# Changes to a two-layer encoder trunk: norm sums by token, routing from unscaled tokens, two gating parts on VectorE, and the output matrix of layer 0 loaded later

## The edit

It has five parts. (1) `ada` items 10 and 11 are summed on VectorE. (2) In the load order `out` 0 and 1 stand behind `ada` 10, `glu` and `ada` 11, and wait for the last product of the state-space outputs (`c_done`) where they waited for the last of its inputs (`vw_ready`). (3) In norms 1 to 4 the sum of squares is made by token (`token_sum`, one column of 128 tokens), the root and the reciprocal run on 128x2, and two small products bring the result back to rows (`rstd_rows`). (4) In the routing, `x` is turned and multiplied with a router scaled by the norm's gain before the norm is known; root, gain and shift are applied behind. (5) The final norm is scaled in part by ScalarE, and the output leaves in four transfers.

```diff
-           ("ada", 8), ("ada", 9), ("out", 0), ("out", 1), ("ada", 10), "glu", ("ada", 11), ("ada", 12), ("ffn", 0), ("ffn", 1),
+           ("ada", 8), ("ada", 9), ("ada", 10), "glu", ("ada", 11), ("out", 0), ("out", 1), ("ada", 12), ("ffn", 0), ("ffn", 1),
-_SLOTS = [0, 1, 2, 4, 1, 2, 0, 2, 1, 1, 1, 0, 1, 3, 4, 2, 0, 1, 2, 5, 6, 1, 0, 3, 4] + [(5, 6, 0, 3, 4, 2, 1)[j % 7] for j in range(3, 33)]
+_SLOTS = [0, 1, 2, 4, 1, 2, 0, 2, 1, 1, 1, 0, 1, 2, 0, 1, 3, 4, 2, 5, 6, 1, 0, 3, 4] + [(5, 6, 0, 3, 4, 2, 1)[j % 7] for j in range(3, 33)]
...
-        ON_VECTOR = (18, 19, 20, 21)
+        ON_VECTOR = (10, 11, 18, 19, 20, 21)
+        LATE_BANK = {20: 5, 21: 5, 22: 0, 23: 5}
+        TOKEN_BANKS = (2, 3, 6, 7)
...
                 if name in (("out", 0), ("out", 1)):
-                    eng.wait_ge(vw_ready, QUADS)
+                    eng.wait_ge(c_done, QUADS)
...
-            eng.wait_ge(h_dve, KD // 2 * (N_NORM + 1))
-            eng.dma_start(out, h[:, :, :]).then_inc(stored, 16)
-            eng.wait_ge(stored, 16)
+            for i, k in enumerate((6, 0, 2, 4)):
+                eng.wait_ge(h_dve, KD // 2 * applied_norms(N_NORM) + i + 1)
+                eng.dma_start(out[:, k:k + 2, :], h[:, k:k + 2, :]).then_inc(stored, 16)
+            eng.wait_ge(stored, 16 * (KD // 2))
...
+                if n:
+                    eng.activation(tok_std, bank[SS_BANK[n]][:, 16:18], ACT.Sqrt, bias=kp("eps"), scale=1.0 / D).then_inc(var_ready, 1)
+                    return
...
+            def gain_final(k):
+                eng.activation(x_gained[:, k, :], x[:, k, :], ACT.Copy, scale=kp("g_fin")[:, k:k + 1]).then_inc(h_act, 1)
...
-            copy_row(10)
-            copy_row(11)
...
+                    eng.activation(tok_hi[:, i % 2, cut], bank[TOKEN_BANKS[i]][:, :], ACT.Copy, scale=tok_rstd[:, i % 2:i % 2 + 1])
+                    eng.activation(h_tok[:, i % 2, cut], bank[TOKEN_BANKS[i]][:, :], ACT.Copy, scale=tok_rstd[:, i % 2:i % 2 + 1])\
+                        .then_inc(tok_act, 1)
...
-                norm_apply(n, final)
+                eng.reciprocal(tok_rstd, tok_std).then_inc(rstd_ready, 1)
+                eng.wait_ge(rows_of_rstd, n if n < 3 else n - 1)
+                if final:
+                    norm_final()
+                else:
+                    norm_apply(n)
+
+            def rstd_of(n):
+                return rstd[:, :] if n == 0 else bank[SS_BANK[n]][:, T:2 * T]
+
+            def norm_final():
+
+                for k in (7, 6):
+                    ins = eng.scalar_tensor_tensor(h[:, k, :], x[:, k, :], kp("g_fin")[:, k:k + 1], rstd_of(4), ALU.mult, ALU.mult)
+                ins.then_inc(h_dve, 1)
+                for c in range(3):
+                    eng.wait_ge(h_act, KD // 2 * 3 + 2 * c + 2)
+                    k = slice(2 * c, 2 * c + 2)
+                    eng.tensor_tensor(h[:, k, :], x_gained[:, k, :], rstd_of(4).unsqueeze(1).to_broadcast([P, 2, T]), ALU.mult)\
+                        .then_inc(h_dve, 1)
...
             states(3)
             norm_v()
             take_columns(8)
+            weigh(10)
             take_columns(9)
             make_gain(1).then_inc(mod_ready, 1)
+            gating()
             take_columns(10)
-            gating()
-            take_columns(11)
+            weigh(11, 0, 6)
 
             eng.wait_ge(glu_ready, 2)
             for i in range(2):
                 eng.wait_ge(sig_ready, i + 1)
                 eng.tensor_tensor(ab[:, 4 + 2 * i:6 + 2 * i, :], ab[:, 4 + 2 * i:6 + 2 * i, :],
                                   ub[:, 2 * i:2 * i + 2].rearrange("p a b c -> p a (b c)"), ALU.mult).then_inc(ab_ready, 1)
+            weigh(11, 6)
+            take_columns(11)
...
+                eng.wait_ge(pd_s, 16)
+                link(eng.tensor_tensor(router_shift, router, mod[:, 72:80].unsqueeze(2).to_broadcast([P, KD, E_N]), ALU.mult))
+                eng.tensor_reduce(shift_sum, router_shift.rearrange("p k e -> p e k"), AX.X, ALU.add).then_inc(router_ready, 1)
+                eng.wait_ge(mod_ready, 4)
+                eng.tensor_tensor(router_gain, router, gain[:, 3, :].unsqueeze(2).to_broadcast([P, KD, E_N]), ALU.mult)\
+                    .then_inc(router_ready, 1)
+                eng.wait_ge(shift_mm, 1)
+                link(eng.tensor_copy(shift_logit, bank[5][:, 0:E_N]))
...
+                for i in range(TT):
+                    ins = eng.scalar_tensor_tensor(logit[:, i, :], bank[4][:, i * E_N:(i + 1) * E_N], tok_rstd[:, i:i + 1], shift_logit,
+                                                   ALU.mult, ALU.add)
+                link(ins)
...
+            def token_sum(n, start=0, end=KD):
+
+                for k in range(start, end):
+                    if k % 2 == 0 or k > 6:
+                        eng.wait_ge(sq_ready, KD * n + k + (2 if k < 6 else 1))
+                    for i in range(TT):
+                        ins = eng.matmul(bank[SS_BANK[n]][:, 16 + i:17 + i], sq_of(n)[:, k, i * P:(i + 1) * P], ones[:, 0:1],
+                                         start=k == 0 and i == 0, stop=k == KD - 1, skip_group_check=True)
+                if end == KD:
+                    ins.then_inc(ss_ready, 1)
+
+            def rstd_rows(n):
+
+                eng.wait_ge(rstd_ready, n + 1)
+                for i in range(TT):
+                    ins = eng.matmul(bank[SS_BANK[n]][:, T + i * P:T + (i + 1) * P], tok_rstd[:, i:i + 1].to_broadcast([P, P]), ident,
+                                     start=True, stop=True, skip_group_check=True)
+                ins.then_inc(rows_of_rstd, 1)
+
+            def token_turn(start, end):
+
+                for k in range(start, end):
+                    for i in range(TT):
+                        ins = eng.transpose(bank[TOKEN_BANKS[2 * (k // 4) + i]][:, (k % 4) * P:(k % 4 + 1) * P],
+                                            x[:, k, i * P:(i + 1) * P], ident)
+                if end % 4 == 0:
+                    ins.then_inc(tok_mm, 1)
+
+            def token_logits(start, end):
+
+                for k in range(start, end):
+                    for i in range(TT):
+                        ins = eng.matmul(bank[SS_BANK[3]][:, i * E_N:(i + 1) * E_N], x[:, k, i * P:(i + 1) * P], router_gain[:, k, :],
+                                         start=False, stop=k == KD - 1, skip_group_check=True)
+                if end == KD:
+                    ins.then_inc(logit_mm, 1)
...
-            ada(10)
...
-            ada_turn(10)
-            ada(11)
+            ada_columns(10)
...
-            ada_turn(11)
...
-            project_item(("out", 0), ab, OUT_BANKS[0:2], 4, lambda pair: None)
-            project_item(("out", 1), ab, OUT_BANKS[2:4], 8, lambda pair: norm_sum(1, 4 * pair, 4 * pair + (2 if pair else 4)))
-            norm_sum(1, 6)
-            ada(12)
+            project_item(("out", 0), ab, OUT_BANKS[0:2], 4, lambda pair: None if pair else ada_columns(11))
+            project_item(("out", 1), ab, OUT_BANKS[2:4], 8, lambda pair: token_sum(1, 4 * pair, 4 * pair + (2 if pair else 4)))
+            token_sum(1, 6)
+            ada(12, 0, 3)
+            rstd_rows(1)
+            ada(12, 3)
...
-                norm_sum(2)
-                ada(16)
+                token_sum(2)
+                ada(16, 0, 3)
+                rstd_rows(2)
+                ada(16, 3)
...
-                        norm_sum(3, 0, 4)
-                    else:
-                        norm_sum(3, 4, 6)
-
-                project_item(("wo", 1), att, WO_BANKS[2:4], KD + 8, between)
-                norm_sum(3, 6)
+                        token_sum(3, 0, 4)
+                        token_turn(0, 4)
+
+                def halfway():
+                    token_sum(3, 4, 6)
+                    token_turn(4, 6)
+                    eng.wait_ge(router_ready, 1)
+                    eng.matmul(bank[5][:, 0:E_N], ones[:, :], shift_sum, start=True, stop=True).then_inc(shift_mm, 1)
+                    eng.wait_ge(router_ready, 2)
+                    token_logits(0, 6)
+
+                project_item(("wo", 1), att, WO_BANKS[2:4], KD + 8, between, halfway)
+                for k in (6, 7):
+                    eng.wait_ge(x_updated, KD * 2 + k + 1)
+                    token_logits(k, k + 1)
+                    token_sum(3, k, k + 1)
+                token_turn(6, 8)
...
-                norm_sum(4)
+                token_sum(4)
+                rstd_rows(4)
```

More of the change, by code:

```diff
@@ L252, in trunk @@
         pick = ph.cut(TT, UNITS * SUB)
-        diag = sq[:, 0:4, :].rearrange("p a (b c) -> p a b c", b=TT)
-        rt = ph.cut(9, TT, E_N)
-        logit, is1, key, one1, rest, one2, taken, place, mine = (rt[:, i] for i in range(9))
+        rt = ph.cut(8, TT, E_N)
+        logit, is1, key, rest, one1, one2, taken, place = (rt[:, i] for i in range(8))
+        both = rt[:, 4:6]
+        mine = ph.cut(2, TT, E_N)
+        router_gain, router_shift = (var[:, 64 * i:64 * i + 64].rearrange("p (k e) -> p k e", k=KD) for i in range(2))
```

(146 more changed lines are left out.)

16 lines of the change are left out of this document (7 added, 9 removed).

## What the kernel has to compute

```python
c_act = silu(c)
for layer in range(2):
    sh_m, sc_m, g_m, sh_f, sc_f, g_f = split(c_act @ ada_w[layer] + ada_b[layer], 6)   # 6 x 1024
    h = rmsnorm(x, norm_mix_g[layer]) * (1 + sc_m) + sh_m
    y = ab_mixer(h, ...) if layer == 0 else mla_mixer(h, ...)   # ab_mixer ends in concat(a_out, b_out) @ w_out
    x = x + g_m * y
    h = rmsnorm(x, norm_ffn_g[layer]) * (1 + sc_f) + sh_f
    y = (silu(h @ w1) * (h @ w3)) @ w2 if layer == 0 else moe(h, ...)
    x = x + g_f * y
return rmsnorm(x, final_g)
# moe: logits = h @ w_router (8 experts), top 2, softmax of the two; each expert is a SwiGLU of inner width 3584
# ab_mixer: half gated MLP over chunks of 128 tokens; half an S5 state space whose output y becomes y * sigmoid(y @ w_glu)
```

## Baseline

| What | Before |
|---|---|
| Time, median of three runs | 1434.56 us |
| Time of the profiled execution, and its span | 1436.93 us, 1435.1 us |
| Mean granted TensorE clock | 0.978 |
| Busy: TensorE, VectorE, ScalarE | 1324.4, 461.4, 314.4 us |
| Share of the chain that ended last: TensorE, DMA | 69%, 19% |
| DMA rate in the slices of the experts | up to 430 GB/s |
| 64 matmul records of an `ada` item, straight after work, and after an idle time | 1.88 us, 3.41 us |
| First expert matmul begins at | 582.44 us |
| Last instruction of the final norm ends at, and the span | 1430.57 us, 1435.1 us |

### Its profile

The page is one execution under the profiler, slowest core; times in us unless marked ns, Lnnn a source line. Parts: engine busy times, 40 slices in busy tenths (PEclk is TensorE's granted clock), DMA queues, the critical chain, the costliest instruction groups (busy, mean ns, idle before and its releaser), DMA issues.

```text
span 1435.1 us, 25303 instructions
## 1 busy us (share of the span) xinstructions
PE 1324.4 (92%) x9512; PEld 732.1 (51%) x9513; DVE 461.4 (32%) x873; ACT 314.4 (22%) x544; POOL 89.9 (6%) x117
## 2 busy tenths in 40 slices
PE   5989899999999997998999998998998998899895
PEld 4876789999988586432333322332332332233234
DVE  4996346555446526333120110110110111011016
ACT  4652235333221313310111010110110111011014
POOL 0151000000000001200000000000000000000000
PEclk8989899999999997999999999999999999999998
DMA  9544857443484408699999999999999999999980
GB/s 398 212 177 172 358 217 291 185 184 123 160 315 159 192 1 348 250 427 427 402 428 430 381 428 427 411 430 429 412 430 429 428 413 429 427 414 430 427 365 30
DMA packets 33117, 466.38 MB, mean 325 GB/s; under 512 B 3680, under 2 KB 3808, under 8 KB 4256
## 3 DMA queue, kind: packets, MB, share of 16 engines
q1 hardware_dynamic: 32832, 464.56, 78.0%
q0 software_dynamic: 224, 0.94, 0.2%
HBM read 464.44 MB, written 1.05 MB: 324 GB/s over the span
## 4 chain that ended last, share of the span: by engine, by line
PE 69%; DMA 19%; DVE 3%; issue 2%; ACT 1%; SPq 0%; POOL 0%; DVEq 0%; PEldq 0%; ACTq 0%
PE psum L1962 23%; DMA ring<-in_moe 18%; PE psum L2027 10%; PE psum L1695 9%; PE psum L1724 4%; PE psum L1976 3%; PE psum L1783 2%; PE psum L1757 1%; PE psum L1666 1%; PE psum L1457 1%; PE psum L2020 1%; DMA ring<-in_pre 1%; PE psum L2041 1%; PE psum L1937 1%; PE psum L1595 1%
## 5 line engine op out<-in xcount | busy, mean ns | idle before, releaser
L1962 PE MATMUL psum<-ring 128*64 128x512 f32 x2016 | 449.7, 595 | 32.8 <-DMA ring<-in_moe 28.0
L1962 PEld LDWEIGHTS psum<-ring 128*64 128x64 f32 x2016 | 138.9, 137 | 315.0 <-issue 314.8
L1371 DVE TENSOR_TENSOR arena<-arena,psum 128x256 f32<-128x256 f32 x77 | 32.4, 421 | 494.0 <-ACT arena L830 491.8
L830 ACT ACTIVATE arena<-psum 128x256 f32<-128x256 f32 x77 | 29.6, 384 | 535.6 <-PE psum L1962 424.0
L1377 DVE TENSOR_TENSOR arena<-arena,psum 128x512 f32 x77 | 53.0, 688 | 217.2 <-PE psum L2027 198.5
L1695 PE MATMUL psum<-sq_r,arena_r 128*128 128x256 f32 x352 | 99.2, 282 | 1.5 <-PE psum L1724 1.5
L1695 PE MATMUL psum<-sq_r,ring_r 128*128 128x256 f32 x352 | 98.6, 280 | 0.0
L1695 PE MATMUL psum<-h_r,arena_r 128*128 128x256 f32 x352 | 98.5, 280 | 0.0
L1126 DVE TENSOR_TENSOR ring_r<-ring,arena_r 128x1024 fp32r<-128x1024 f32 x66 | 77.1, 1221 | 56.3 <-ACT arena_r L734 56.3
L515 POOL COPY ring<-arena 128x512 f32 x77 | 46.2, 616 | 759.1 <-PE psum L1962 641.3
L2027 PE MATMUL psum<-ring,arena 128*64 128x512 f32 x336 | 80.5, 600 | 6.2 <-DMA ring<-in_moe 6.2
(11 more groups left out here) (344 smaller groups left out, 1466.7 us busy)
## 6 DMA issues: line engine op xcount, KB each, us to landing
ring<-in_moe SPq DMA_DIRECT2D x168, 2048.0 KB, 19.3
ring<-in_pre SPq DMA_DIRECT2D x48, 2048.0 KB, 12.6
ring<-in_pre SPq DMA_DIRECT2D x5, 1024.0 KB, 5.5
ring<-in_pre SPq DMA_DIRECT2D x1, 1536.0 KB, 13.0
arena<-in_pa SPq DMA_DIRECT2D x1, 1154.0 KB, 5.5
x<-in_x SPq DMA_DIRECT2D x1, 1024.0 KB, 7.5
out<-h SPq DMA_DIRECT2D x1, 1024.0 KB, 3.9
ring<-in_pre SPq DMA_DIRECT2D x1, 768.0 KB, 9.7
```

The costliest lines, as they stand in the source:

```text
L830: eng.activation(by_tile(act_e[:, s, :]), up_part(side, s, 0), ACT.Silu).then_inc(e_silu, 1)
L1371: eng.tensor_tensor(by_tile(act_e[:, s, :]), by_tile(act_e[:, s, :]), up_part(side, s, 1), ALU.mult)\
L1962: ins = eng.matmul(bank[UP_BANK[side][s]][64 * j:64 * j + 64, :], hg_now[:, side, s, 4 * h + k, :], w[:, k, j, :], start=h == 0 and k == 0 ...
```

## Forecast, written ahead of the run

Loads were taken to bind layer 0's output product and the experts, TensorE elsewhere. The sum was 1434.6 + 7 (output product) - 7 (routing) - 5 (final norm) = 1429.6 us; predicted 1430 us, from 1423 to 1438.

## Timing with the edit

Run time stayed within half a per cent, up by 0.42%.

The changed kernel takes 1441.48 us (median of 17 runs, 1434.4 to 1443.97) beside 1434.7 us for the kernel before in the same series. The ratio is 1.0042, with a 95% interval of 1.0029 to 1.0054: slower by about 6 us (6.8 us by the medians). The time lies outside the range that was given and on the other side.

What follows compares the result with a forecast made beforehand.

Steps and rivals of the forecast that it cites:

- 7 us lost at layer 0's output product: Layer 0's output product: later landing and lower clock, less a cheaper sum under 0.5 us, lose about 7 us.
- 12 us won in routing and final norm: Routing and experts' start 7 us earlier, final norm 5 us shorter; both subtracted from 1434.6 us.
- relieved of two `ada` items: Layer 0's output product: TensorE, spared 5.3 us of products, only waits longer and returns at the lower clock, 1.5 us more.
- The later load of the output matrix: Layer 0's output product: `out` 0 and 1 queue ahead of `ffn` 2, which lands at about 194.7, 5.9 us later.
- 1438 us as the other way out: Output product delayed by 12 us, as VectorE also frees slots late; time ends at 1438 us; chance of slower 0.24.
- Norms 1 and 2 "give nothing": Norms 1 and 2: `ada` products stand under their reciprocals, so no gain; sum by token about 3.2 us, much as before.
- Routing 7 us: Routing: product before 5 us longer, chain behind from 13.5 to some 2.5 us; with slots and gather, experts 7 us earlier.
- final norm 5 us: Final norm: reciprocal of 1.76 us nearly goes, root and scaling lose 2 us, four output transfers hide about 1.5 us.
- the choice of slots: Routing: the choice of slots and the earlier first gather give 1 to 2 us more.

## Afterwards

### Why the prediction was wrong

The prediction said 1430 us, faster than 1434.6 us, as a sum of 7 us lost at layer 0's output product and 12 us won in routing and final norm. Measured was a ratio of 1.0042, 6 us slower. The kernels below nest, each one with one more part of the change than the one above, so each part has a price by the ratios to the kernel before, which was measured beside them in each of three series:

| Kernel | Ratio | Step |
|---|---|---|
| Routing and final norm alone | 0.9966 | -4.9 us |
| and conditioning items 10 and 11 on VectorE | 1.0006 | +5.7 us |
| and norms 1 and 2 by token | 1.0024 | +2.6 us |
| and the output matrix loaded later (the change) | 1.0042 | +2.6 us |

**The main cause is the early stage: around layer 0's output product and in norm 2, the change loses 0.76%, about 11 us, while routing and final norm win only 4.9 us.** About half of the loss is the move of two conditioning items to VectorE. That step is clear of the intervals (0.9952 to 0.998 and 0.9992 to 1.0021). Each of the last two is not; together, 1.0006 to 1.0042, they are. In the profiled runs the changed kernel is 5.6 us behind at the start of the dense SwiGLU (220.5 and 214.9 us), 7.8 us at the second mixer's first product, and 4.4 us at the first expert product, which the prediction had 7 us early. Another part of the 11 us shows only in the times: over all their runs the mean granted clock is 0.973 in the changed kernel, 0.979 in the kernel with routing and final norm alone, and 0.982 in the kernel before.

1. *"TensorE, relieved of two `ada` items (5.3 us), only waits longer, and comes back at the lower clock: 1.5 us more."* This is the step that failed most. The longer wait and the lower clock behind it were foreseen, but priced at 1.5 us. Measured, the move costs 5.7 us beside routing and final norm and 1.0065, some 9 us, alone. Before, TensorE idled only 0.2 us ahead of the sum of squares: the two items were exactly the work that filled the wait. In the traces of the kernel with routing and final norm alone and of the one that has the move besides, the dense SwiGLU begins at 214.7 and 218.6 us. The 3.9 us are three: the item on the path lands 1.9 us later (188.15 and 190.06 us), as it is issued when VectorE has taken item 11 and freed its slot; the sum behind an idle time of 6.4 us takes 3.5 us instead of 2.0 us at the lower clock, the 1.5 us of the forecast; and a pause in the conditioning products behind grows from 1.15 to 1.64 us. The profiled run of the second kernel (1431.41 us) was 5 us below its median. Why the other runs lose 2 us more here, and 6 us more with the move alone, is open. The loss goes with the clock: with the move alone the mean granted clock over six runs is 0.976, beside 0.982 over the 17 of the kernel before in that series.

2. *The later load of the output matrix.* The forecast let the item on the path land 5.9 us later, counted from state-space outputs that end at 156.6 us as before. The wait did lengthen by 6.1 us (38.3 us instead of 32.2 us from the last output to the landing), but the outputs ended at 153.0 us, and at 149.4 us with the new load order and wait alone, so the item landed 2.5 us later in the changed kernel, and 1.1 us earlier with the new order and wait alone. That these alone cost 1.0055, some 8 us, close to the 7 us forecast for the stage, is then in part luck. The forecast took the later load for nearly the whole loss of the stage. In the full change it costs 2.6 us: the other parts make TensorE idle there without it, 6.4 us with the matrix at its old place and 9.0 us in the changed kernel. Putting back the old wait but not the old order gave 1.0024 as well. The prediction named 1438 us as the other way out, with the output product 12 us late as slots on VectorE come free late. The late slots are there, but they cost 1.9 us of landing, and the rest of the loss came from elsewhere.

3. *Norms 1 and 2 "give nothing".* Wrong: they cost 2.6 us by the ratios, which is within the intervals, and 4.9 us by the traces. The sum by token was rightly taken to cost as much as the old one (3.7 us for 32 records at 0.115 us, where 3.2 us was forecast), but the clock behind it was not thought of. With the same landing at 190.0 us the next product took 9.52 us behind the narrow sum and 6.92 us behind the wide one, at a granted clock of 0.62 and 1.00. The two small products that bring rows back take 1.15 us, and norm 2's stretch grew from 7.7 to 9.7 us, with TensorE busy all through.

4. *Routing 7 us and final norm 5 us.* Right in sign, wrong in size: 4.9 us for both. In the changed kernel the first gather comes 3.3 us sooner after the start of the second mixer's last product (40.7 us instead of 44.0 us). The chain behind that product did shrink, from 13.5 to 3.1 us where 2.5 us was forecast, and the choice of slots gave the 1.2 us that it should; but the product with the new work in it grew by 8.4 us where 5 us was forecast. In the kernel with these two parts alone its last 32 records took 10.4 us, 6.92 us before: 3.5 us given back. In the changed kernel that stretch has a clock of 0.83, before it had 1.00. In the final norm the reciprocal fell from 1.76 to 0.18 us, but the sum rose from 3.73 to 5.9 us, and bringing rows back cost 1.24 us; its stretch fell by 1.6 us only, from 17.1 to 15.5 us, against 5 forecast. How much the lower clock takes there is partly chance: in the five traces that have it, this sum took 5.73 to 6.04 us four times and 3.92 us once, when the clock fell later in it.

Steps 3 and 4 share one omission: each product was priced at the full clock. The forecast counted a lower clock only behind an idle time, as the chain before shows it (64 records in 3.41 us after a pause, 1.88 us without). The Trainium skill, page "TensorE: Matmul & The Clock Gate", section "What's actually happening", says that a block in the chip sets the clock by how busy TensorE has been. The runs here agree for idle time; but at 415 to 425 us of the changed kernel's trace TensorE is busy in every microsecond by the profile and the clock still falls, 0.94 and then 0.72, where it stayed at 1.00 with the wide sum. Here the measurement decides: a full busy share in the profile did not keep the clock up.

### What to carry to other kernels

Work that fills the wait for a load can be free where it stands: before moving it to another engine, look at what the engine does instead, and at the clock that it comes back with. Price a matmul stage at the clock that the new mix of work will have: one-column sums took as long here as the wide ones that they replaced, and the same product took 9.52 us behind the one and 6.92 us behind the other. Where several parts of a change press on one gap, measure them nested and alone; here the later load and the moved items cost 8 and 9 us alone, and 2.6 and 5.7 us, about 8 us, in the full change.

### What the runs showed of the hardware

- Behind a sum by one-column products the clock fell from 2.4 to 1.2 GHz with no idle time ahead: at norm 2 the mean granted clock was 0.72 to 0.75 behind it in all three traces that had it, and 1.00 in all five that had the wide sum. In one of the three it fell as the sum ended, between 419.5 and 420.0 us, ahead of any other small product.
- A float32 product with 128x128 weights and one column took 0.115 us a record at the full clock (3.70 us for 32) and 0.22 us at the lower one (3.57 us for 16, at a granted clock of 0.50).
- Time and clock vary together from run to run of one kernel: that with routing and final norm alone ran from 1425.43 us, at a mean clock of 0.984, to 1434.75 us, at 0.976. The Trainium skill, page "TensorE: Matmul & The Clock Gate", section "What's actually happening", says that the number of slow products varies from run to run of the same kernel; these runs agree in that their mean clock varies.
